# A decoder layer on eight cores: value products in groups that hold both head groups

## The edit

The groups of blocks are formed anew. Before, blocks of the jobs were taken one after another, four to a group, at most two jobs in one. Now the two jobs of the same branch and row, one of each head group, are taken together and their blocks put in turn: g0, g1, g0, g1. For that, the jobs of the branches `c` and `s` of the lower rows stand in the order c g0, c g1, s g0, s g1. There are 33 groups before and after. The two strings of events are written anew from first to last; in them some weight splits change engine (KS and the low part of SM from GpSimd to VectorE, QB1's low part from VectorE to GpSimd, QB0's high part from GpSimd and Z3's from VectorE to ScalarE), as do some scalings and copies. The diff, with only the first lines of each string:

```diff
 ORDER = """
-root.0 sq.0 scale.0 root.1 high.dve.SM low.pool.SM.0 low.pool.SM.1 scale.1 spread sq.1 low.pool.SM.2 root.2 x.0 sq.2
-sq.3 low.pool.SM.3 root.3 scale.2 x.1 sm.0 scale.3 xv.2 sq.4 scale.4 sq.5 root.4 scale.5 x.3 root.5 sm.1 x.4
...
+scale.0 root.0 scale.1 high.dve.SM low.dve.SM.0 sq.0 spread root.1 sq.1 root.2 x.0 sq.2 scale.2 x.1 low.dve.SM.1 sq.3
+scale.3 x.2 root.3 high.act.QI0 sq.4 sq.5 scale.4 gains root.4 root.5 sm.0 x.3 sm.1 scale.5 x.4 norm.sm.0
...
 ATTENTION = """
-qk.0 qk.1 dscale.0 qk.2 qk.3 pscale.1 t.0 high.act.O0 dscale.2 qk.4 qk.5 t.1 pscale.3 qk.6 low.pool.O0.0 t.2
-pscale.4 qk.7 pv.0 pv.1 low.pool.O0.1 low.pool.O0.2 t.3 t.4 pscale.5 select.1 qk.8 low.pool.O0.3 pv.2 t.5 dscale.6
...
+qk.0 qk.1 qk.2 high.act.O0 dscale.0 qk.3 dscale.1 dscale.2 qk.4 low.pool.O0.0 qk.5 t.0 dscale.3 qk.6 t.1 low.pool.O0.1
+pscale.4 qk.7 pscale.5 low.pool.O0.2 pv.0 select.1 t.2 t.3 pv.1 qk.8 low.pool.O0.3 pscale.7 qk.9 tv.4 pv.2 pv.3
...
@@ -477,7 +477,7 @@
         top = NR - 1
         jobs = [(br, top, g) for br in "sc" for g in range(NG)]
         jobs += [("w", r, g) for r in reversed(range(NR)) for g in range(NG)]
-        jobs += [(br, r, g) for r in reversed(range(top)) for g in range(NG) for br in "cs"]
+        jobs += [(br, r, g) for r in reversed(range(top)) for br in "cs" for g in range(NG)]
         FIRST_A = len(jobs)
         jobs += [("a", r, g) for r in reversed(range(NR)) for g in range(NG)]
         assert len(jobs) == N_JOBS
@@ -492,12 +492,14 @@
         def job_width(job):
             return N_C if job[0] == "c" else SPAN * (job[1] + 1) - first_key(job)
 
-        blocks = [(n, b) for n, job in enumerate(jobs) for b in range(-(-job_width(job) // P))]
+
+        def blocks_of(n):
+            return [(n, b) for b in range(-(-job_width(jobs[n]) // P))]
+
         chunks = []
-        for block in blocks:
-            if not chunks or len(chunks[-1]) == 4 or block[0] >= chunks[-1][0][0] + 2:
-                chunks.append([])
-            chunks[-1].append(block)
+        for n in range(0, N_JOBS, NG):
+            both = [block for pair in zip(blocks_of(n), blocks_of(n + 1)) for block in pair]
+            chunks += [both[at:at + 4] for at in range(0, len(both), 4)]
         last_chunk = {b[0]: k for k, c in enumerate(chunks) for b in c}
         chunk_dve = [k in T_DVE for k in range(len(chunks))]
```

More of the change, by code:

```diff
@@ L168 @@
 ORDER = """
-root.0 sq.0 scale.0 root.1 high.dve.SM low.pool.SM.0 low.pool.SM.1 scale.1 spread sq.1 low.pool.SM.2 root.2 x.0 sq.2
-sq.3 low.pool.SM.3 root.3 scale.2 x.1 sm.0 scale.3 xv.2 sq.4 scale.4 sq.5 root.4 scale.5 x.3 root.5 sm.1 x.4
-high.act.QI0 root.6 gains norm.sm.0 root.7 low.dve.QI0.0 sq.6 low.dve.QI0.1 sm.2 sq.7 x.5 high.act.QI1 norm.sm.1
-scale.6 low.dve.QI1.0 sm.3 norm.sm.2 qi.0 x.6 sq.8 norm.sm.3 scale.7 root.8 tr.sm.1 scale.8 sm.4 tr.qi.0
-low.dve.QI1.1 tr.sm.0 tr.sm.2 high.dve.KC low.pool.KC.0 sm.5 low.pool.KC.1 xv.7 norm.sm.4 x.8 qi.1 low.pool.KC.2
@@ new lines @@
+scale.3 x.2 root.3 high.act.QI0 sq.4 sq.5 scale.4 gains root.4 root.5 sm.0 x.3 sm.1 scale.5 x.4 norm.sm.0
+low.dve.QI0.0 root.6 sm.2 sq.6 tr.sm.0 norm.sm.1 scale.6 low.dve.QI0.1 high.act.QI1 x.5 sm.3 low.dve.QI1.0 sq.7
+norm.sm.2 qi.0 root.7 xv.6 norm.sm.3 scale.7 sq.8 tr.sm.1 low.dve.QI1.1 root.8 high.dve.KC tr.qi.0 scale.8 sm.4 sm.5
+x.7 norm.sm.4 qi.1 norm.sm.5 tr.sm.3 tr.sm.2 x.8 low.pool.KC.0 low.pool.KC.1 sm.6 sigmoid norm.sm.6 sm.7 tr.sm.5
+tr.sm.6 norm.sm.7 low.pool.KC.2 low.pool.KC.3 tr.qi.1 tr.sm.4 kc.0 tr.sm.7 rest.kc.0 score.0 score.1 score.2 score.3
@@ new lines @@
+high.dve.KS kc.1 out.kc.0 low.dve.KS.0 score.4 high.act.QB0 pos score.5 kc.2 low.dve.KS.1 out.kc.1 score.6 out.kc.2
+low.pool.QB0.0 score.7 search out.kc.3 bit.30 low.pool.QB0.1 low.pool.QB0.2 low.pool.QB0.3 bit.29 bit.28 kc.3 bit.27
+bit.26 ks.0 up.0 high.dve.QA0 high.act.QB1 bit.25 low.pool.QB1.0 norm.ks.0 low.pool.QB1.1 qb.0 low.pool.QB1.2 ks.1
+norm.up.0 low.pool.QB1.3 cmp up.1 low.pool.QA0.0 bit.24 low.pool.QA0.1 add bit.23 bit.22 norm.ks.1 bit.21
+low.pool.QA0.2 tr.ks.0 bit.20 bit.19 up.2 ks.2 gate.0 low.pool.QA0.3 cmpout rows.qb.0 norm.up.1 norm.ks.2 qb.1 bit.18
@@ new lines @@
+norm.up.2 tr.up.0 qa.0 high.dve.QA1 up.3 ks.3 low.dve.QA1.0 tr.up.1 up.4 bit.17 low.dve.QA1.1 tr.ks.1 tr.kc.0
+low.dve.Z0.0 norm.ks.3 norm.up.3 ks.4 high.act.Z0 tr.qb.0 norm.ks.4 low.dve.Z0.1 tr.ks.2 qa.1 bit.16 rows.qb.1 tr.up.2
+norm.up.4 bit.15 tr.up.3 bit.14 ks.5 up.5 norm.ks.5 rows.qa.0 tr.ks.3 norm.up.5 low.dve.Z1.0 low.dve.Z1.1 high.act.Z1
+z.0 tr.ks.4 tr.ks.5 ks.6 bit.13 tr.up.4 up.6 low.dve.KW.0 high.act.KW tr.up.5 norm.ks.6 low.dve.KW.1 norm.up.6 bit.12
+bit.11 z.1 ks.7 tr.ks.6 up.7 norm.ks.7 kw.0 norm.up.7 bit.10 tr.qb.1 tr.up.6 rows.qa.1 low.pool.Z2.0 bit.9 bit.8
@@ L189 @@
+low.pool.Z2.1 low.pool.Z2.2 high.act.Z2 bit.7 kw.1 norm.kw.0 low.pool.Z2.3 kw.2 tr.kw.0 tr.qa.1 high.act.Z3 norm.kw.1
+tr.up.7 bit.6 tr.ks.7 kw.3 kw.4 norm.kw.2 bit.5 norm.kw.3 tr.kw.1 bit.4 low.pool.Z3.0 kw.5 bit.3 bit.2 kw.6
+low.pool.Z3.1 norm.kw.4 kw.7 bit.1 norm.kw.5 norm.kw.6 tr.kw.4 low.pool.Z3.2 tr.kw.2 tr.qa.0 bit.0 norm.kw.7 tr.kw.3
+low.pool.Z3.3 z.2 tr.kw.5 select.0 tr.kw.7 z.3 tr.z.0 tr.kw.6 tr.z.1
 """
 ATTENTION = """
-qk.0 qk.1 dscale.0 qk.2 qk.3 pscale.1 t.0 high.act.O0 dscale.2 qk.4 qk.5 t.1 pscale.3 qk.6 low.pool.O0.0 t.2
@@ new lines @@
+pscale.4 qk.7 pscale.5 low.pool.O0.2 pv.0 select.1 t.2 t.3 pv.1 qk.8 low.pool.O0.3 pscale.7 qk.9 tv.4 pv.2 pv.3
+low.pool.O1.0 t.5 t.6 pv.4 dscale.8 low.pool.O1.1 dscale.6 qk.10 select.2 t.7 select.3 t.8 low.pool.O1.2 low.pool.O1.3
+pv.5 qk.11 qk.12 pscale.10 t.9 dscale.9 t.10 pv.6 select.4 pv.7 qk.13 select.5 pv.8 dscale.11 t.11 low.pool.O2.0 t.12
+qk.14 dscale.13 pv.9 qk.15 pv.10 pv.11 dscale.12 t.13 qk.16 qk.17 dscale.14 pscale.15 t.14 qk.18 qk.19 pv.12 pv.13
+pscale.16 qk.20 pscale.17 t.15 select.6 low.pool.O2.1 qk.21 dscale.18 t.16 pv.14 tv.17 qk.22 qk.23 pscale.22 dscale.19
@@ L203 @@
+low.pool.O2.2 pscale.20 pv.15 pv.16 pv.17 pscale.23 t.18 dscale.21 qk.24 low.pool.O2.3 t.19 qk.25 low.pool.O3.0 tv.20
+qk.26 pv.18 dscale.24 t.21 pv.19 dscale.25 pv.20 tv.22 low.pool.O3.1 qk.27 low.pool.O3.2 tv.23 t.24 qk.28
+low.pool.O3.3 qk.29 pv.21 dscale.27 t.25 t.26 pv.22 dscale.26 y.1 pv.23 pv.24 pscale.28 pv.25 t.27 t.28 qk.30 qk.31
+pscale.30 tv.29 ylow.1 pv.26 pscale.31 pv.27 pv.28 pscale.29 outb.0 outb.1 t.30 pv.29 t.31 t.32 pv.30 y.0 pv.31 pv.32
+ylow.0
 """
```

## The program it belongs to

```python
h = rms_norm(x, norm_g[l])
proj = h @ w_in[l]
...
o_a = dsa_attention(q_a, k_a, v_a, q_idx, k_idx, w_idx, bias_a)
...
o_b = nsa_attention(q_b, k_c, v_c, k_s, v_slc, k_w, v_win, gates, bias_b)
y = jnp.concatenate([o_a * jax.nn.silu(z_a), o_b * jax.nn.silu(z_b)], axis=-1)
x = x + y @ w_out[l]
```

## The kernel as it stood

| | |
|---|---|
| median of 3 runs | 269.79 us (269.52 to 270.05) |
| profiled execution, span of its slowest core | 268.8 us (the eight cores: 264.9 to 268.8) |
| TensorE (PE) busy | 249.5 us, 93% |
| VectorE (DVE) busy | 199.2 us, 74% |
| ScalarE (ACT) busy | 155.8 us, 58% |
| GpSimd (POOL) busy | 144.9 us, 54% |
| mean granted TensorE clock, cores | 0.968 to 1.000 |

### Its profile

The page is one execution under the profiler, slowest core; times in us unless marked ns, Lnnn a source line. Parts: engine busy times, 40 slices in busy tenths (PEclk is TensorE's granted clock), DMA queues, the critical chain, the costliest instruction groups (busy, mean ns, idle before and its releaser), DMA issues. The chain is left out here.

```text
span 268.8 us, 5091 instructions; the slowest of 8 cores (264.9 to 268.8 us)
## 1 busy us (share of the span) xinstructions
PE 249.5 (93%) x1796; PEld 218.2 (81%) x1796; DVE 199.2 (74%) x397; ACT 155.8 (58%) x487; POOL 144.9 (54%) x167
## 2 busy tenths in 40 slices
PE   8579999998999999998999998985997999999995
PEld 3379998995878998998899998974876877668975
DVE  0359869613869999969997999999899686683352
ACT  4445987365356368658889365668955474463020
POOL 2196574735999012847552573751599866855000
PEclk9957999999999999999999999999799799999999
DMA  5999108052002550090440834999000005000002
GB/s 151 294 330 346 65 4 245 20 197 101 1 2 77 182 212 1 5 304 6 160 157 2 219 101 77 223 224 350 39 4 0 0 2 217 18 2 0 4 0 78
DMA packets 16555, 29.70 MB, mean 111 GB/s; under 512 B 1169, under 2 KB 13329, under 8 KB 15506
## 3 DMA queue, kind: packets, MB, share of 16 engines
q1 hardware_dynamic: 16528, 29.38, 35.6%
q10 hardware_dynamic: 2, 0.00, 0.0%
HBM read 28.86 MB, written 0.52 MB: 109 GB/s over the span
## 5 line engine op out<-in xcount | busy, mean ns | idle before, releaser
L701 POOL TENSOR_TENSOR w_low<-w_raw,w_high 128x512 fp32r<-128x512 f32 (+1 forms) x36 | 53.7, 1492 | 13.7 <-DVE w_high L1002 9.9
L1279 PE MATMUL ps<-w_high,ht_parts 128*128 128x256 f32 (+1 forms) x384 | 52.0, 290 | 0.0
L1279 PEld LDWEIGHTS ps<-w_high,ht_parts 128*128 128x128 f32 x384 | 48.4, 197 | 0.1
L1051 DVE TENSOR_SCALAR_CACHE_REDUCE selmask<-score,topk_state 128x1024 bf16<-128x1024 f32 x33 | 44.0, 1334 | 0.9
L668 POOL TENSOR_SCALAR ssq<-ssq 128x1 f32<-128x1 f32 (+2 forms) x24 | 10.3, 431 | 39.9 <-ACT va L801 30.7
L767 ACT ACTIVATE junk<-ps 128x64 bf16<-128x64 f32 (+2 forms) x74 | 16.9, 247 | 22.6 <-PE ps L1279 21.8
L1279 PE MATMUL ps<-w_low,ht_parts 128*128 128x256 f32 (+1 forms) x192 | 27.4, 287 | 0.2 <-POOL w_low L701 0.2
L1279 PEld LDWEIGHTS ps<-w_low,ht_parts 128*128 128x128 f32 x192 | 25.1, 198 | 0.5 <-POOL w_low L701 0.5
L978 ACT ACTIVATE attention<-ps 128x512 f32<-128x512 f32 (+2 forms) x29 | 15.9, 562 | 11.5 <-PE ps L1447 11.5
L669 POOL TENSOR_TENSOR ssq<-ssq,minus_half 128x1 f32<-128x1 f32 (+2 forms) x24 | 20.7, 864 | 2.5
L1279 PE MATMUL ps<-w_high,hq_parts 128*128 128x256 f32 (+1 forms) x160 | 21.6, 288 | 0.2 <-ACT nat L840 0.2
(11 more groups left out here) (195 smaller groups left out, 570.7 us busy)
## 6 DMA issues: line engine op xcount, KB each, us to landing
w_raw<-in_w_chunks SPq DMA_DIRECT2D x16, 1024.0 KB, 8.0
x_in<-in_x SPq DMA_DIRECT2D x8, 512.0 KB, 12.8
attention<-in_lines SPq DMA_DIRECT2D x8, 256.0 KB, 7.9
w<-in_w_cmp SPq DMA_DIRECT2D x1, 1024.0 KB, 5.9
wo_raw<-in_w_chunks SPq DMA_DIRECT2D x1, 1024.0 KB, 6.8
w_raw<-in_w_narrow SPq DMA_DIRECT2D x1, 896.0 KB, 10.1
attention<-in_lines SPq DMA_DIRECT2D x4, 192.0 KB, 7.6
x_in<-in_xq SPq DMA_DIRECT2D x1, 512.0 KB, 11.1
```

The lines of the kernel that those rows point to most:

```text
L701: nc.gpsimd.tensor_tensor(lo.bitcast(F32R), raw, hi, ALU.subtract).then_inc(s_wlo_pool, 1)
L1051: link(nc.vector.tensor_scalar(selmask[:, :], score, at, start, op, ALU.add, accum_out=into))
L1279: last = mm(bank[:, 0:w.shape[1]], h.bitcast(F32R), w, start=begin, stop=end)
```

## A guess before measuring

TensorE was taken to bound the kernel from about 185 us to the end. 269.8 us less 8.6 saved, plus 2 of returning waits, 1 for the first group and 0.6 for later waits, gave about 264.8 us, range 260.8 to 268.8.

## On the chip

The kernel now needs 5.3% less time.

The changed kernel takes 256.03 us (median of 4 runs), against 269.92 us for the kernel before beside it: 13.9 us less, a ratio of 0.9474 (95% interval 0.9446 to 0.9502). The spans of the eight cores in the profiled execution are 249.3 to 253.3 us, the granted TensorE clock 0.973 to 1.000.

What follows compares the result with a forecast made beforehand.

Steps and rivals of the forecast that it cites:

- the mechanism of the pairs: Value products in the attention: matmuls of the two head groups write different output halves and run side by side, 0.62 against 1.02 us.
- 38 of 124 blocks stood in mixed groups, so 86 blocks save 0.10 us each, 8.6 us: Value products: 86 blocks newly in groups of both head groups go from 0.255 to 0.155 us each, saving TensorE 8.6 us.
- the number of groups, the transposes and the logits stay as they are: TensorE in the attention: 33 groups, transposes and logits unchanged; no gain or loss counted for them.
- 3.6 us of the saving come back as waits: Attention: 2 us lost at 185 to 215 us, 1 us at the first group's two softmaxes, 0.6 us in later waits.
- ahead of the attention 0 us, 2 us either way: Before 185 us: same products, only their order and the engine of some weight splits differ; 0 us, 2 us either way.
- The way to the other side: Whole kernel: later VectorE split and search steps open 10 us of waits, about 271 us; chance of slower 0.11.

## Looking back

### Why the prediction was wrong

**The size.** It said 264.8 us in a range of 260.8 to 268.8 us, and the kernel takes 256.0 us. The direction held, and so did the mechanism of the pairs; two terms put at nothing did not. It forecast 5.0 us, all of them from the regrouping. The kernel gained 13.9 us: 3.7 us ahead of the attention (forecast 0), 3.7 us from the attention's new order of events (no term in the sum), and 6.5 us from the groups (forecast 8.6 - 3.6 = 5.0 us). These three account for the 8.9 us that the forecast fell short.

**The main cause, as shown.** Value products of the two head groups write different halves of the output partitions, and TensorE runs such neighbours side by side. With the products of both head groups sent to the same half (all but the one that opens each sum), and nothing else changed, the kernel took 264.2 us instead of 256.0 us, and a group of eight matmuls 1.02 us instead of 0.59 us. With the old groups in the new order of events it took 262.8 us. So of the 13.9 us gained, 6.5 us are the groups, given an order that suits them; 3.7 us are the attention's new order of events on the old groups, and 3.7 us the new order ahead of the attention (alone: 269.7 to 266.0 us). The 6.5 us are the difference of two gains, 13.9 us with the new groups and 7.4 us with the old ones, each taken against the kernel before as it ran beside them. The new groups without the new orders made the kernel 2.8 us slower, so the parts hold in this order only.

The Trainium skill, "TensorE: Matmul & The Clock Gate", section "Part 3: Packing small matmuls — row/col tiling", has matmuls with outputs in distinct column groups run concurrently, with starts some 4 ns apart. The trace agrees: the pairs of the kernel before start 0.01 us apart, and sharing one half takes the gain away.

**The step "38 of 124 blocks stood in mixed groups, so 86 blocks save 0.10 us each, 8.6 us".** The count was a little off: 40 blocks stood in such groups, so 84 change, which gives 8.4 us at the predicted price. With the order of events held, regrouping took the products from 27.8 to 18.1 us, 9.7 us. What the term lacked is the compressed blocks: their weights fill 63 rows instead of 128, and between products the weight load starts 0.17 us late at each change from 128 rows to 63 and back. The old groups have seven such gaps, the new ones none: 1.2 us, an estimate, which leaves 8.5 us for the pairs, the predicted 0.10 us a block. A group with one such block took 1.17 us in the kernel before, where its neighbours took 1.02 us, so it could have been read there.

**The step "the number of groups, the transposes and the logits stay as they are".** True of the counts, but taken to mean that TensorE's work is otherwise the same, and there it failed. The price of a product group depends on what stands before and after it: a weight load of 64 columns behind transposes with 128 starts 0.17 us late, and so does the load on the way back. The new order puts the products in 19 runs instead of 30. With the old groups and the two orders the products were busy 30.6 us and 27.8 us, the traces hold 55 and 34 gaps of this length between loads (21 x 0.17 = 3.6 us, an estimate), and the kernel gained 3.7 us. That the gaps make up all of this gain was worked out, not run. I gave the new attention string no value on TensorE; its runs of products could have been counted in the diff.

The Trainium skill, "TensorEngine Tiling (Array Packing)", section "Key Properties", says that a change of tiling mode drains TensorE. The trace agrees, at 0.17 us each: the gap stands between transposes with weights of 128 columns and products with 64, and not between transposes and products that both have 128.

**The step "3.6 us of the saving come back as waits".** From the kernel before to the kernel after, TensorE's idle time in the attention rose by 1.3 us, from 7.8 to 9.1 us. But the fear behind the step was right: with the new groups under the old orders idle time rose to 16.9 us and the kernel was slower than before, 272.5 us. The first group waited 3.6 us for two softmaxes instead of 1.8 us for one, 1.8 us more where 1 us was estimated. The new attention order took this away, by more logits ahead of the first transposes among other things, and was worth 12.6 us on these groups. I had one deduction of 3.6 us for a thing that is 9 us without the order and 1.3 us with it. That VectorE gets near full where the saving lands was seen rightly: 14.2 and 14.3 us of 15, after 12.9 and 12.6 us. About 3 of the 9.7 us that the products lost did not reach the end. Between the kernel with old groups in the new orders and the kernel after, TensorE's idle time in the attention rose from 81.7 - 75.4 = 6.3 us to 9.1 us and its granted clock fell from 0.98 to 0.96. Nearly all of its longer waits end with VectorE's work; that VectorE holds the saving back is what these rows suggest, and it wasn't run by itself.

**The step "ahead of the attention 0 us, 2 us either way".** It was -3.7 us. From the compressed keys' first unit at 57 us to the first logits TensorE needed 124.4 us before and 119.9 us after:

```profile
56.90:181.30 124.40, 119.40 (x881) 109.41 (x880) 106.20 (x204) 80.66 (x311) 69.47 (x80) 1.00 0.40 114
```

```profile
57.00:176.90 119.90, 117.89 (x878) 109.61 (x877) 101.89 (x200) 80.81 (x305) 63.47 (x78) 1.00 0.45 115
```

Idle time fell from 5.0 to 2.0 us, and busy time by 1.5 us. Waits of TensorE that the first trace had in that stretch (2.1 us for ScalarE's normed keys, 2.4 us for VectorE's transposed keys and queries) are 0.3 us after, and 1.5 us of new ones for split weights and the compressed keys stand in their place. I had read that TensorE was busy nearly all of every stretch and took the few per cent left for nothing; in 124 us they were 5.0 us. Which of the moved events did it wasn't isolated; that the new order alone gives 3.7 us was.

**The way to the other side** was new waits of 10 us over the kernel. They exist, 9 us of them, but only where the groups change and the order doesn't.

### What to carry to other kernels

Products that use half of the output partitions should stand in pairs that use both halves, and in long runs between work of the other weight width; count the runs as well as the matmuls. Blocks that fill fewer rows of the weights should not stand among full ones; here that was worth an estimated 1.2 us. Such a regrouping makes each group wait for two producers, so judge it together with an order of events laid out for it: alone it lost 2.8 us here, with its order it gained 6.5 us. A stage that is 96% busy still holds 4% of its length.

### What had not been expected of the hardware

The pairing doesn't need the blocks in turn. In the kernel before, the group at 240.41 us has its four `vs` matmuls (head group 1) first in the program and its four `va` matmuls (head group 0) behind them, yet they start as `vs`, `va`, `vs`, `va`, at 240.41, 240.42, 240.57 and 240.58 us. Two adjacent blocks of each head group in one group took 0.60 to 0.62 us, in turn 0.59 us.

Between products, a weight load of 63 rows after one of 128 rows, or the other way round, starts 0.17 us late (at 221.18 us in the kernel before, for one), as one of 64 columns does after a transpose's 128.

A wait of 3.5 us costs more than itself: with the new groups in the old orders the granted clock stood at 0.50 for 5.6 us behind it.
